# Head stage of a fused two-block model on one core: four score-weight buffers, Fourier products after the first scores, per-head norms on ScalarE, and an earlier split of half of the output weights

## The chip, the cores and the metric

The kernel runs on one core of a Trainium2 chip. The metric is the device time in microseconds (us) of one execution; below it is the median of several. The core's engines run their own instruction streams and wait for one another on semaphores: TensorE (PE, matrix products), VectorE (DVE), ScalarE (ACT), GpSimd (POOL) and SyncE (SP), which here issues all DMA transfers. All arithmetic is fp32 in result; the large products are done three times on rounded halves (high x high, high x low, low x high).

## The reference

A hybrid block of depth 2 (mixers and a feed-forward net, 256 rows of 1024) is followed by a second block: modulation by a conditioning vector, a mixer with four mLSTM heads (512 columns) and a Fourier mix (the other 512), an output projection, and a hierarchical mixture of 16 experts. The change is in the mixer of the second block. Cut to it:

```python
q, k, v, act, z, u = mixer_features(h)           # h @ w_in, short conv, 4x4 headwise maps
for each head and direction (forward, backward):
    b = cumsum(log_sigmoid(f_gate)); m_t = running max
    s = (q @ k.T) * exp(log decay + input gate - m_t)      # masked, chunks of 128
    h += (s @ v) / maximum(abs(sum(s)), exp(-m_t))
hn = (h - mean) * rsqrt(var + eps)               # per head, 128 columns
m = (hn * norm_w + skip * act) * silu(z)
f = real(fft2(u)) @ w_fourier                    # per group of 128
x = x + gate1 * rmsnorm(concat(m, f) @ w_out)
h2 = modulate(rmsnorm(x), shift2, scale2)
x = x + gate2 * rmsnorm(moe(h2))                 # router, 2 of 16 experts per row
```

## The kernel before, in words

Every engine's order of work is written out by hand; `sec` holds the order in which results take the eight PSUM banks, with `room` (wait until the bank is free), `done`, `ready` (wait until the result is there), `moved` and `arrived`. A result can take its bank only when the one ahead of it in that bank has been moved, so the bank list (`second_banks`) also orders work across engines.

The mixer of the second block runs so. TensorE makes twelve qkv products (`qkv0` to `qkv11`, one bank each of four, L1190); ScalarE copies two of three (L1704), VectorE the third (L2279). Then the gates (L1197), `u` (the Fourier input, L752 to L754), and meanwhile VectorE's scans (cumulative sums and maxima of the gates, L2336 to L2346). The Fourier mix is `fp` (a cosine/sine product, L743), a copy, `fy` (the product with `w_m`, L1231 and L1233), and sums and differences of `fy` on VectorE (L2351 to L2353) into `yT[:, 4:8]`. The gate rows are transposed (`rT`, L1240); ScalarE copies them (`rcol`, `emn`). Per head h: TensorE broadcasts the maxima (`rb`, L1251) and makes the scores (`qk`, L1257); ScalarE makes the weights `E` by eight exponentials (L1788); GpSimd masks the four diagonal blocks (L2765); VectorE multiplies scores and weights (`weigh`, L2363); TensorE multiplies by v (`o{h}0` and `o{h}1` for the two directions, L743); VectorE normalises and adds (`combine`, L2376 to L2384). `E` has two buffers, by h % 2, and there is one bank for each direction's result.

Then the heads are normed: statistics (L2396), `root` on GpSimd (L2687), the norm (L2403), transposes (`hT`, L1310), a scaled copy (L1805), skip and gate (L2407, L2409), and the split of the result into high and low halves (`y_h`, `y_l`). The output projection (`out_proj2`, 96 products) takes the Fourier half first (k = 4 to 7) and the head half after it. Its weights arrive in m slots 1 (k = 4 to 7) and 0; ScalarE rounds them to the high halves (L1797, L1800) and GpSimd subtracts (`rest_of_out`, L2757). `rc` is a row constant of the router (L743 with 20 columns); VectorE adds the bias (`b_all`, L2448) ahead of `gated_add`, which brings the projection into x (L2422, L2427). After the router the experts run in passes over 96 weight pieces of 1 MiB (each expert has six) that SP loads into places (`ring_half`): ten after `o31`, four after `out_half`, then as places come free (L700). `unread` products (L760) are products whose result nobody reads.

## Time and profile before

| | |
|---|---|
| median of 3 runs | 1002.79 us (1001.38 to 1002.86) |
| the profiled execution: its time, its span | 1003.33 us, 1001.6 us |
| busy in the span: PE, DVE, ACT, POOL | 96%, 64%, 38%, 7% |
| DMA over the span | 251.90 MB, mean 251 GB/s |
| chain that ended last, by engine | PE 90%, DMA 3%, DVE 2%, ACT 2%, POOL 1%, issue 1% |
| chain, last lines | experts' products L1432 10% and L1448 6% |
| granted PE clock, mean of the span | 0.986 |

A page of the profile is one execution; times count from the start of its span, and the 1.7 us between span and time lie around it. "Granted clock" is 1.00 at 2.4 GHz and 0.50 at 1.2 GHz. The busy share of PE says little here: its instructions are pipelined and it is busy in nearly every slice. The mixer stage whose order changes lies between 667 and 765 us, the expert passes from 779 us on.

### The profile page before, as it was taken

To read this page: it belongs to the slowest core of one execution; us is meant where nothing else is said; L and a number is where in the kernel's file an instruction comes from. 1 tells how busy PE (TensorE), PEld (TensorE's weight loads), DVE (VectorE), ACT (ScalarE), POOL (GpSimd) and SP (SyncE) were. 2 spreads that over 40 slices of the span, in tenths; PEclk is the share of its full clock that TensorE was granted. 3 is DMA by queue.
4 is the path that set the end of the run, shared out by engine and by line. 5 is a ranking of instruction groups with operands and counts; after the bars stand their busy time and mean duration, and the time that the engine had idled before them with its cause. 6 is when DMAs were issued, how large, how long until landed. Compare 5 with 4: busy or idle time off the path is not lost.

```text
span 1001.6 us, 14566 instructions
## 1 busy us (share of the span) xinstructions
PE 961.2 (96%) x5798; PEld 750.2 (75%) x5798; DVE 636.5 (64%) x1255; ACT 376.7 (38%) x587; POOL 68.8 (7%) x111
## 2 busy tenths in 40 slices
PE   8999999999999999999999999999988999999983
PEld 7868889999999968879999999985777344444431
DVE  6898679888766689769889856664565711111112
ACT  6233634343533214643534354543823231211111
POOL 0002000000000002000100000200551000000000
PEclk9999999999999999999999999999999999999997
DMA  9723385757461640577787656321169999999992
GB/s 361 304 85 148 113 327 207 297 215 288 168 243 54 247 173 18 235 285 283 280 359 280 275 180 261 126 89 42 43 282 422 383 418 383 420 422 421 400 421 100
DMA packets 30441, 251.90 MB, mean 251 GB/s; under 512 B 3888, under 2 KB 4144, under 8 KB 6064
## 3 DMA queue, kind: packets, MB, share of 16 engines
q1 hardware_dynamic: 30384, 251.14, 63.1%
q8 instruction: 35, 0.57, 0.2%
q14 instruction: 22, 0.18, 0.0%
HBM read 250.08 MB, written 1.05 MB: 251 GB/s over the span
## 4 chain that ended last, share of the span: by engine, by line
PE 90%; DMA 3%; DVE 2%; ACT 2%; issue 1%; POOL 1%; SPq 0%; DVEq 0%; POOLq 0%
PE bank L752 18%; PE bank L753 18%; PE bank L754 18%; PE bank L1432 10%; PE bank L743 9%; PE bank L1448 6%; DMA blocks_w<-in_experts 2%; PE bank L1403 1%; PE bank L1385 1%; PE bank L772 1%; PE bank L1190 1%; DMA kwi_w<-in_w_in 1%; PE bank L812 1%; ACT m L1788 1%; PE bank L760 0%
## 5 line engine op out<-in xcount | busy, mean ns | idle before, releaser
L752 PE MATMUL bank<-h_h,fw_h 128*128 128x256 f32 x704 | 195.5, 278 | 1.4 <-issue 1.4
L754 PE MATMUL bank<-h_h,fw_l 128*128 128x256 f32 x704 | 195.3, 277 | 0.0
L753 PE MATMUL bank<-h_l,fw_h 128*128 128x256 f32 x704 | 195.2, 277 | 0.0
L2191 DVE TENSOR_TENSOR fw_l<-blocks_w,fw_h 128x1024 fp32r<-128x1024 f32 x132 | 156.3, 1219 | 3.3 <-ACT fw_h L1628 3.3
L752 PEld LDWEIGHTS bank<-h_h,fw_h 128*128 128x128 f32 x704 | 132.3, 188 | 4.4 <-issue 2.6
L753 PEld LDWEIGHTS bank<-h_l,fw_h 128*128 128x128 f32 x704 | 132.4, 188 | 1.7
L754 PEld LDWEIGHTS bank<-h_h,fw_l 128*128 128x128 f32 x704 | 132.3, 188 | 0.0
L1628 ACT ACTIVATE fw_h<-blocks_w 128x1024 fp32r<-128x1024 f32 x132 | 129.7, 1049 | 4.7 <-DMA blocks_w<-in_ffn 4.7
L1656 ACT ACTIVATE acts<-bank 128x256 f32<-128x256 f32 x44 | 16.9, 384 | 195.6 <-PE bank L754 195.6
L2234 DVE SCALAR_TENSOR_TENSOR m<-m,scratch 128x512 f32<-128x512 f32 x128 | 90.2, 746 | 0.0
L752 PE MATMUL bank<-fw_h,a 128*128 128x512 f32 x176 | 69.3, 394 | 0.0
L753 PE MATMUL bank<-fw_l,a 128*128 128x512 f32 x176 | 69.3, 394 | 0.0
L754 PE MATMUL bank<-fw_h,a 128*128 128x512 f32 x176 | 69.2, 393 | 0.0
L2535 DVE TENSOR_TENSOR const<-const,bank 128x512 f32<-128x512 f32 x8 | 5.5, 686 | 84.3 <-PE bank L1432 84.3
L2215 DVE TENSOR_TENSOR acts<-acts,bank 128x256 f32<-128x256 f32 x44 | 18.5, 419 | 59.4 <-ACT acts L1656 59.4
L2543 DVE SCALAR_TENSOR_TENSOR y<-bank,scratch,y 128x512 fp32r<-128x512 f32 x16 | 12.0, 751 | 62.1 <-ACT y L1899 62.1
L2018 DVE SCALAR_TENSOR_TENSOR scratch<-scratch,prm 128x256 f32<-128x256 f32 x120 | 50.2, 478 | 0.0
L1432 PE MATMUL bank<-blocks_w,scratch 128*64 128x512 f32 (+2 forms) x184 | 49.3, 594 | 0.0
L1432 PE MATMUL bank<-m,scratch 128*64 128x512 f32 (+1 forms) x216 | 48.9, 593 | 0.0
L743 PE MATMUL bank<-acts,blocks_w 128*128 128x256 f32 x192 | 41.8, 379 | 0.0
L743 PEld LDWEIGHTS bank<-acts,blocks_w 128*128 128x128 f32 x192 | 36.5, 190 | 5.8 <-issue 1.0
L754 PEld LDWEIGHTS bank<-fw_h,a 128*128 128x128 f32 x176 | 33.1, 188 | 7.4
(421 smaller groups left out, 1859.6 us busy)
## 6 DMA issues: line engine op xcount, KB each, us to landing
blocks_w<-in_ffn SPq DMA_DIRECT2D x22, 2048.0 KB, 7.9
m<-in_experts SPq DMA_DIRECT2D x40, 1024.0 KB, 12.2
blocks_w<-in_experts SPq DMA_DIRECT2D x33, 1024.0 KB, 9.4
m<-in_w_ada SPq DMA_DIRECT2D x24, 1024.0 KB, 8.7
m<-in_w_in SPq DMA_DIRECT2D x11, 2048.0 KB, 9.5
blocks_w<-in_ffn SPq DMA_DIRECT2D x22, 1024.0 KB, 4.9
m<-in_w_out SPq DMA_DIRECT2D x6, 2048.0 KB, 7.5
extra<-in_experts SPq DMA_DIRECT2D x12, 1024.0 KB, 10.9
```

The costliest lines, as they stand in the source:

```text
L743: ins = pe.matmul(out_, lhsT, rhs, start=first and n == 0, stop=last and n == len(pairs) - 1, skip_group_check=not (first and last))
L752: pe.matmul(out_, xh, wh, start=first and i == 0, stop=False, skip_group_check=True)
L753: pe.matmul(out_, xh, wl, start=False, stop=False, skip_group_check=True)
L754: ins = pe.matmul(out_, xl, wh, start=False, stop=last and i == n - 1, skip_group_check=True)
L1432: ins = pe.matmul(to(name)[rows, :], xg[:, p % 2, k, rows], weights(p, kind, h, e)[:, (k - 4 * h) * 512:(k - 4 * h + 1) * 512], start=k == ...
L1448: ins = pe.matmul(to(f"eD{p}{c}")[rows, :], hidden_t[:, j, rows], weights(p, 2, h, e)[:, (j - 2 * h) * D + c * 512:(j - 2 * h) * D + (c + ...
L1628: act.activation(fw_h[:, 1 - slot, at], blocks_w[:, slot, at], ACT.Copy).then_inc(ffn_hi, 1)
L1656: act.activation(sga[:, j, :], to(f"gu{j}")[:, 0:T], ACT.Silu).then_inc(silu_ready, 1)
L2018: ins = dve.scalar_tensor_tensor(conv[:, g, :], shifted, c, conv[:, g, :], ALU.mult, ALU.add)
L2191: dve.tensor_tensor(fw_l[:, slot, at], blocks_w[:, slot, at], f32(fw_h[:, 1 - slot, at]), ALU.subtract)\
L2215: dve.tensor_tensor(sga[:, j, :], sga[:, j, :], to(f"gu{j}")[:, T:2 * T], ALU.mult).then_inc(a_step, 1)
L2234: dve.scalar_tensor_tensor(part, w[:, k * 512:(k + 1) * 512], cs[:, c, row:row + 1], part, ALU.mult, ALU.add)\
```

## The change

1. ScalarE rounds w_out's slot 1 between the qkv copies (into `wo_c`, on top of `extra`) and waits for that slot's load first; GpSimd makes the four low halves at once.
2. The `fy` products move behind the scores of heads 0 and 1. Their banks change from 6, 7 to 4, 5. ScalarE copies all of `fy` to SBUF (`f_all`), and VectorE forms sums and differences later, from SBUF, between heads (`fourier_sums`).
3. `E` has four buffers, one per head, in m slots 2 and 3; the order of products over the heads is written out.
4. Statistics, root and norm are done per head; the norm itself is an ACTIVATE with scale and bias on ScalarE (`head_norm`), with a `shift` made by VectorE.
5. The Fourier half of the projection is cut into results 0, 1 and 2, 3 with the transposes of the heads between them.
6. `rc` was 8 products on TensorE in mid-projection; now VectorE multiplies and reduces (`rc_sum`), and one product behind the projection adds over the partitions.
7. Places of the expert ring: `extra` comes behind the halves of blocks_w, m2, m3 and m1 instead of first.

```diff
-    for p in range(2):
-        b.add(6 + p, f"fy{p}")
     b.add(5, "rT")
+    for p in range(2):
+        b.add(4 + p, f"fy{p}")
...
-        E = Region(m[:, 2, :], 4096).take(2, 2, 4, T)
+        E = [Region(m[:, s, :], 4096, 2048 * n).take(2, 4, T) for s in (2, 3) for n in range(2)]
-        ring_half = [extra[:, n, :] for n in range(EXTRA)]
-        ring_half += [r[:, h * 2048:(h + 1) * 2048] for r in ring for h in range(2)]
+        ring_half = [r[:, h * 2048:(h + 1) * 2048] for r in ring for h in range(2)]
+        ring_half[-2:-2] = [extra[:, n, :] for n in range(EXTRA)]
...
 # TensorE
-            head_scores(0)
-            for h in range(MH):
-                if h + 1 < MH:
-                    head_scores(h + 1)
-                head_values(h)
+            for h in range(2):
+                head_rows(h)
+                head_scores(h)
+            fourier_rows()
+            head_rows(2)
+            head_values(0)
+            head_scores(2)
+            head_rows(3)
+            head_values(1)
+            head_scores(3)
+            head_values(2)
+            head_values(3)
...
-            pe.wait_ge(wo_lo, 5)
-            ins = out_proj2((4, 5, 6, 7), True, False)
-            ins.then_inc(out_half, 1)
-            for p in range(2):
-                pe.wait_ge(hn_ready, 1)
...
-            sec.done(chain(to("rc")[:, 0:NG + NE], [(modc[:, 2, k, 0:1].to_broadcast([P, P]), w_rt[:, k, :]) for k in range(KD)]), "rc")
-            pe.wait_ge(wo_lo, 9)
+            pe.wait_ge(wo_lo, 5)
+            out_proj2((4, 5, 6, 7), True, False, (0,))
+            head_columns(0)
+            out_proj2((4, 5, 6, 7), True, False, (1, 2))
+            head_columns(1)
+            out_proj2((4, 5, 6, 7), True, False, (3,)).then_inc(out_half, 1)
             for h in range(0, MH, 2):
+                pe.wait_ge(wo_lo, 7 + h)
                 pe.wait_ge(y_lo, h + 2)
                 out_proj2((h, h + 1), False, h + 2 == MH)
+            pe.wait_ge(rc_ready, 1)
+            sec.room(pe, "rc")
+            sec.done(pe.matmul(to("rc")[:, 0:NG + NE], const[:, K_ONES:K_ONES + P], rc_sum, start=True, stop=True), "rc")
...
 # ScalarE
+            act.wait_ge(m_in[1], M01 + 32)
             for n in range(12):
                 if n % 3 < 2:
                     copy(f"qkv{n}", qkvT[:, n % 3, n // 3, :], to(f"qkv{n}")[:, :])
+                else:
+                    act.activation(wo_c[:, n // 3, :], m[:, 1, n // 3 * D:(n // 3 + 1) * D], ACT.Copy).then_inc(wo_hi, 1)
...
+            def head_norm(h):
+                act.wait_ge(shift_ready, h + 1)
+                for t in range(NT):
+                    n = t * MH + h
+                    part = h_rows[:, t, h * DH:(h + 1) * DH]
+                    ins = act.activation(part, part, ACT.Identity, scale=rstd[:, n:n + 1], bias=shift[:, n:n + 1])
+                ins.then_inc(hn_ready, 1)
+            head_weights(0)
+            head_weights(1)
+            for p in range(2):
+                sec.ready(act, f"fy{p}")
+                ins = act.activation(f_all[:, 2 * p:2 * p + 2, :], to(f"fy{p}")[:, :].rearrange("p (g t) -> p g t", g=2), ACT.Copy)
+                sec.moved(ins, f"fy{p}")
+            head_weights(2)
+            act.wait_ge(m_in[0], M01 + 32)
+            rounded_out((0, 1))
+            head_weights(3)
+            act.wait_ge(fy_summed, 1)
+            act.activation(fy_h[:, :, :], yT[:, 4:8, :], ACT.Copy).then_inc(fy_hi, 1)
+            head_norm(0)
+            rounded_out((2, 3))
+            head_norm(1)
+            head_norm(2)
...
 # VectorE
+            def head_stats(h):
+                for t in range(NT):
+                    n = t * MH + h
+                    S.then(dve.bn_stats(bst[:, n, :], h_rows[:, t, h * DH:(h + 1) * DH]))
+                    ins = dve.bn_aggr(bag[:, n, :], bst[:, n, :])
+                ins.then_inc(h_var, 1)
...
             weigh(0)
-            for h in range(MH):
-                if h + 1 < MH:
-                    weigh(h + 1)
-                combine(h)
+            weigh(1)
+            combine(0)
+            head_stats(0)
+            fourier_sums()
+            weigh(2)
+            combine(1)
+            head_stats(1)
+            head_shift(0)
+            weigh(3)
+            combine(2)
+            head_stats(2)
+            head_shift(1)
+            combine(3)
+            head_stats(3)
+            head_shift(2)
+            head_results(0)
+            head_shift(3)
+            head_results(1)
...
 # GpSimd
+            for n in range(4):
+                rest_of_out(n)
...
+            for h in range(MH):
+                masked_weights(h)
+            head_root(0)
+            pool.wait_ge(fy_hi, 1)
+            pool.tensor_tensor(y_l[:, 4:8, :], yT[:, 4:8, :], f32(fy_h[:, :, :]), ALU.subtract).then_inc(wo_lo, 1)
+            rest_of_out(4)
+            head_root(1)
+            rest_of_out(5)
+            head_root(2)
+            head_root(3)
+            rest_of_out(6)
+            rest_of_out(7)
```

**TensorE at the first heads.** The rows before, from the last Fourier products (L1231, L1233) over the transposes of the gate rows (L1240, L1242) to the broadcasts (L1251), scores (L1257) and value chains (L743):

```order
L1231 MATMUL bank<-scratch 128x129
L1233 MATMUL bank<-scratch 128x127
L1240 MATMUL bank<-const,blocks_w 128x36 x4
L1242 MATMUL bank<-const,blocks_w 128x36 x2
L1251 MATMUL bank<-blocks_w,const 128x256 x2
L1257 MATMUL bank<-blocks_w 128x256 x4
L1251 MATMUL bank<-blocks_w,const 128x256 x2
L1257 MATMUL bank<-blocks_w 128x256 x4
```

And the changed kernel's, where L1232 and L1234 are the transposes, L1257 the broadcasts, L1266 the scores, L1246 and L1248 the Fourier products:

```order
L1232 MATMUL bank<-const,blocks_w 128x36 x4
L1234 MATMUL bank<-const,blocks_w 128x36 x2
L1257 MATMUL bank<-blocks_w,const 128x256 x2
L1266 MATMUL bank<-blocks_w 128x256 x4
L1257 MATMUL bank<-blocks_w,const 128x256 x2
L1266 MATMUL bank<-blocks_w 128x256 x4
L1246 MATMUL bank<-scratch 128x129
L1248 MATMUL bank<-scratch 128x127
L1246 MATMUL bank<-scratch 128x129
L1248 MATMUL bank<-scratch 128x127
L1246 MATMUL bank<-scratch 128x129
L1248 MATMUL bank<-scratch 128x127
```

One more pair of L1246 and L1248 follows, then the broadcast of head 2 and the values of head 0. The eight Fourier products moved from ahead of the transposes to behind the scores of head 1.

**VectorE between heads.** Before, between the combining of two heads (L2384 ends one, L2376 begins the next) there is only a weighing (L2363):

```order
L2384 SCALAR_TENSOR_TENSOR scratch<-bank,scratch 128x128 x2
L2363 SCALAR_TENSOR_TENSOR m<-bank,m 128x512 x4
L2376 TENSOR_TENSOR scratch<-bank,scratch 128x2
L2377 SCALAR_TENSOR_TENSOR scratch<-bank,scratch 128x2
L2378 RECIPROCAL scratch<-scratch 128x2
L2382 TENSOR_SCALAR scratch<-bank,scratch 128x128 x2
L2376 TENSOR_TENSOR scratch<-bank,scratch 128x2
```

Changed, behind the combining of head 0 (L2419 is its last line) come statistics (L2427, L2428) and the Fourier sums (L2442 to L2444) ahead of the weighing of head 2 (L2398):

```order
L2419 SCALAR_TENSOR_TENSOR scratch<-bank,scratch 128x128 x2
L2427 BN_STATS scratch<-scratch 128x6
L2428 BN_AGGR scratch<-scratch 128x2
L2427 BN_STATS scratch<-scratch 128x6
L2428 BN_AGGR scratch<-scratch 128x2
L2442 COPY acts<-scratch 128x4
L2443 TENSOR_TENSOR acts<-scratch 128x2x127
L2444 TENSOR_TENSOR acts<-scratch 128x2x127
L2442 COPY acts<-scratch 128x4
L2443 TENSOR_TENSOR acts<-scratch 128x2x127
L2444 TENSOR_TENSOR acts<-scratch 128x2x127
L2398 SCALAR_TENSOR_TENSOR m<-bank,m 128x512 x4
```

The statistics stood behind all heads and the Fourier sums ahead of all; both now stand in the row between the heads.

**TensorE at rc.** Before, behind the Fourier half of the projection, stand the transposes of the heads (L1310) and rc (L743 with 20 columns), and then the head half begins:

```order
L1310 MATMUL bank<-const,scratch 128x128 x8
L743 MATMUL bank<-scratch 128x20 x8
L752 MATMUL bank<-wo_a,y_h 128x512
L753 MATMUL bank<-w_l,y_h 128x512
L754 MATMUL bank<-wo_a,y_l 128x512
```

Changed, the end of the head half and what follows it (L1340 is rc, L764 the unread products, L1354 the transposes of x):

```order
L756 MATMUL bank<-wo_b,y_h 128x512
L757 MATMUL bank<-w_l,y_h 128x512
L758 MATMUL bank<-wo_b,y_l 128x512
L1340 MATMUL bank<-scratch,const 128x20
L764 MATMUL bank<-const 128x256 x5
```

Eight 20-column products in mid-projection became one behind its end.

## Rows read from the trace of the kernel before

**Rows 1.** the chain that ended last: start us, us, what

```profile
960.98 21.19 DMA blocks_w<-in_experts
```

**Rows 2.** SyncE's DMA issues: start us, us, engine line op

```profile
733.03 0.81 SPq L700 DMA_DIRECT2D extra<-in_experts  x2
...
782.67 0.80 SPq L700 DMA_DIRECT2D extra<-in_experts  x2
```

**Rows 3.** windows of the whole core: engines busy, clock, DMA share, GB/s

```profile
780.00:785.00 5.00, 5.00 (x26) 1.61 (x24) 4.41 (x20) 1.40 (x2) 0.00 (x0) 1.00 0.64 215
...
790.00:800.00 10.00, 8.21 (x34) 3.03 (x32) 4.71 (x16) 1.31 (x3) 0.00 (x0) 0.83 1.01 424
...
820.00:840.00 20.00, 20.00 (x95) 11.11 (x95) 2.75 (x12) 9.44 (x14) 0.00 (x0) 1.00 0.95 373
```

**Rows 4.** the source line L680, w_out's loads, with landing times

```profile
L680 SPq DMA_DIRECT2D m<-in_w_out x2: 328/328/328, 667.4 to 697.3; - x2
...
DMA to landing us min/median/max: 7.3/7.4/7.6
```

**Rows 5.** timeline of ScalarE: start us, us, engine line op [idle before]

```profile
673.32 1.67 ACT L1704 ACTIVATE blocks_w<-bank 128x512 f32<-128x512 f32 x3
...
705.93 5.51 ACT L1788 ACTIVATE m<-bank,scratch 128x256 f32<-128x256 f32 x16
...
712.16 4.00 ACT L1797 ACTIVATE w_l<-m 128x1024 fp32r<-128x1024 f32 x4
```

**Rows 6.** timeline of TensorE, mixer and output projection

```profile
670.76 10.47 PE L1190 MATMUL bank<-scratch,m 128*128 128x512 f32 x24
682.21 2.78 PE L1197 MATMUL bank<-blocks_w,m 128*32 128x512 f32 x24 [0.98 <-DVE blocks_w L2279]
...
701.55 0.39 PE L1231 MATMUL bank<-scratch 128*128 128x129 f32 x2
...
703.48 0.43 PE L1240 MATMUL bank<-const,blocks_w 36*128 36x36 f32 x4
...
732.76 0.48 PE L752 MATMUL bank<-w_l,fy_h 128*128 128x512 f32 x1
...
744.88 1.86 PE L743 MATMUL bank<-scratch 128*128 128x20 f32 x16
748.37 0.63 PE L752 MATMUL bank<-wo_a,y_h 128*128 128x512 f32 x1 [1.63 <-DVE y_l L2413]
...
752.09 0.39 PE L752 MATMUL bank<-wo_a,y_h 128*128 128x512 f32 x1
...
760.86 0.40 PE L754 MATMUL bank<-wo_b,y_l 128*128 128x512 f32 x1
```

**Rows 7.** timeline of GpSimd, two rests of w_out

```profile
728.11 4.66 POOL L2757 TENSOR_TENSOR w_l<-m,wo_a 128x1024 fp32r<-128x1024 f32 x2
```

**Rows 8.** timeline of VectorE, mixer to the gated add

```profile
704.08 0.41 DVE L2352 TENSOR_TENSOR acts<-bank,scratch 128x254 f32<-128x254 f32 x1
...
709.94 2.48 DVE L2363 SCALAR_TENSOR_TENSOR m<-bank,m 128x512 f32<-128x512 f32 x4 [5.12 <-POOL m L2765]
...
723.03 0.15 DVE L2376 TENSOR_TENSOR scratch<-bank,scratch 128x2 f32<-128x2 f32 x1
...
725.90 2.48 DVE L2363 SCALAR_TENSOR_TENSOR m<-bank,m 128x512 f32<-128x512 f32 x4 [0.45 <-DVE scratch L2384]
...
734.39 0.29 DVE L2396 BATCH_NORM_STATS2 scratch<-scratch 128x6 f32<-128x128 f32 x1
...
737.18 0.27 DVE L2396 BATCH_NORM_STATS2 scratch<-scratch 128x6 f32<-128x128 f32 x1
...
760.53 1.41 DVE L2422 SCALAR_TENSOR_TENSOR scratch<-bank,rstd,scratch 128x512 f32<-128x512 f32 x2 [7.25 <-POOL rstd L2687]
```

**Rows 9.** timelines of GpSimd and VectorE, layer 0

```profile
83.67 1.78 POOL L2717 TENSOR_TENSOR blocks_w<-blocks_w,scratch 128x256 f32<-128x256 f32 x1
...
83.66 1.21 DVE L1975 TENSOR_TENSOR w_l<-m,w_l 128x1024 fp32r<-128x1024 f32 x1
```

More of the change, by code:

```diff
@@ L435, in build @@
         ft_at = again.at
-        f_odd = again.take(4, T)
+        f_all = again.take(4, T)
         w_rt = again.take(KD, NG + NE)
@@ L439, in build @@
         bst, bag = again.take(8, 6), again.take(8, 2)
+        shift = again.take(2 * MH)
         emn, rcol = again.take(NT, ROWS), again.take(4, ROWS)
@@ L462, in build @@
         slot_w = again.take(TURNS)
+        rc_sum = again.take(NG + NE)
         cs, modc = keep.take(KD, 2), keep.take(4, KD, 2)
@@ L1244, in _, with fourier_rows, head_rows @@
             sec.done(ins, "rT")
-            def head_scores(h):
+            def fourier_rows():
+                for n in range(2):
+                    sec.arrived(pe, f"wm{n}")
+                for p in range(2):
+                    sec.arrived(pe, f"fp{p}")
+                    sec.room(pe, f"fy{p}")
+                    for g in range(2):
+                        pe.matmul(to(f"fy{p}")[:, g * T:g * T + FREQ], w_m[:, 0, 2 * p + g, :], fP[:, 2 * p + g, 0:FREQ],
+                                  start=True, stop=True)
+                        ins = pe.matmul(to(f"fy{p}")[:, g * T + FREQ:(g + 1) * T], w_m[:, 1, 2 * p + g, :],
+                                        fP[:, 2 * p + g, FREQ:], start=True, stop=True)
+                    sec.done(ins, f"fy{p}")
+            def head_rows(h):
                 sec.room(pe, f"rb{h}")
@@ L1807, in _ @@
                 sec.moved(ins, f"hT{p}")
[L1808 to L1810 removed]
+                for h in (2 * p, 2 * p + 1):
+                    act.wait_ge(y_ready, h + 1)
+                    act.activation(y_h[:, 4 + h, :], yT[:, h, :], ACT.Copy).then_inc(y_hi, 1)
             def result_squares(name, squares):
@@ new lines, in fourier_sums @@
+            def fourier_sums():
+                for p in range(2):
+                    sec.arrived(dve, f"fy{p}")
+                    rows, parts = yT[:, 4 + 2 * p:6 + 2 * p, :], f_all[:, 2 * p:2 * p + 2, :]
+                    even, odd = parts[:, :, 1:FREQ - 1], parts[:, :, FREQ:]
+                    dve.tensor_copy(rows[:, :, 0:FREQ:FREQ - 1], parts[:, :, 0:FREQ:FREQ - 1])
+                    dve.tensor_tensor(rows[:, :, 1:FREQ - 1], even, odd, ALU.add)
+                    ins = dve.tensor_tensor(rows[:, :, T - 1:FREQ - 1:-1], even, odd, ALU.subtract)
+                ins.then_inc(fy_summed, 1)
```

130 lines of the change are left out of this document (49 added, 81 removed).

## The prediction

> **What bounds the kernel now.** I read, in this order, the chain that ended last, the issues and windows of the transfers, and the timelines of the four engines between 667 and 764 us. The chain's tail is [rows 1]: the last expert piece takes 21.19 us to land, at 982.2 us. So the end looks like transfers. But their stream has holes. Its 96 pieces of 1 MiB start at 733.03 [rows 2]; 19 go before anything is consumed, at 1.05 MB / 424 GB/s = 2.47 us each, so with some 1.3 us of latency they are through at about 781.3, while SP issues the next only at 782.67, when pass 0 has read its first half [rows 2]. [Rows 3] show the hole: 215 GB/s in 780 to 785, worth 5 x (1 - 215/424) = 2.45 us, and 373 GB/s in 820 to 840, worth 2.4 us, where SP waits for places again. Both are closed by TensorE's progress. So if the expert passes start b earlier and the first issue comes a earlier, the end moves by b while b - a stays below 4.85 us.
>
> What starts the passes is the second block's mixer and the router behind it, where TensorE, VectorE and ScalarE wait for one another. There lies the change.
>
> **The front: w_out's upper half (a loss).** ScalarE now waits for slot 1 of w_out ahead of the first qkv copy. Its load is issued at 667.4 and takes 7.3 to 7.6 us [rows 4], so it lands at 674.8; before, that copy started at 673.32 [rows 5]. TensorE's fifth product needs the bank that it frees. A copy's pitch is 1.67/3 = 0.56, so the bank is free at 675.45; a product (two records) takes 10.47/12 = 0.87 us [rows 6], so it would have started at 674.25 and now starts at 675.5. Behind it is all of TensorE's work. The four roundings of 1.0 us (4.00 for four, [rows 5]) stand between the copies; stepping through the twelve banks TensorE then keeps its pace to 682.4, and the gates start at 683.45 against 682.21 [rows 6]: **+1.25 us**, kept all the way. GpSimd takes the four rests (2.33 us each, [rows 7]) from 677 to 687, where it was idle, and its eight small memsets fit before 705.
>
> **Fourier behind the scores.** Eight products from 701.55 to 703.48 stood ahead of the rT transposes [rows 6], and two ScalarE copies ahead of rcol. Now rT follows the fp products: 701.55 + 1.25 = 702.8. From rT to the exponentials of head 0 were 705.93 - 703.48 = 2.45 us [rows 5, 6] and from there to VectorE's first weighing 709.94 - 705.93 = 4.0 [rows 8]. So the weighing starts at 709.25 against 709.94.
>
> **The heads: VectorE becomes the limit.** With four E buffers ScalarE and GpSimd run ahead and VectorE's gaps close; in exchange it gets the sums and the statistics between the heads. From [rows 8]: a weighing 2.48; combining a head 725.45 - 723.03 = 2.42 (725.90 less the 0.45 of idle); a pair of statistics (737.18 - 734.39)/7 = 0.40, 0.8 per head; four Fourier sums at 0.41, with two tiny copies 1.7; a shift 0.17, like the smallest instructions there. To the point at which the last chain of head 3 may start (combine 2 done) these are 4 weighings, 3 combines, 2 statistics, the sums, one shift and 0.5 of small waits: 9.9 + 7.3 + 1.6 + 1.7 + 0.2 + 0.5 = 21.2, so 730.45. That chain takes 1.65 (half of the 3.3 of a head), and the output projection starts at 732.1 against 732.76 [rows 6]: **-0.7 us**, front included. The first expert issue moves with it: a = 0.7. So the 1.25 in front and the 3.5 of work put between the heads eat nearly all that the buffers and the moved products give here.
>
> **The output projection: the gain.** Before, from 732.76 to the end of the last product (760.86 + 0.23) are 28.3 us [rows 6]: 96 products at 0.233 = 22.4, eight transposes 0.87, then the 8 thin rc products (16 records, 744.88 to 746.74), a wait of 1.63 for the rest of y, and nine products at 0.41 instead of 0.233 between 748.37 and 752.09, which lose 1.62. The last three, 5.1 us, leave this place. Is something else late instead? The transposes of heads 0 and 1 want norm 1 (731.5, needed at 734.9). Those of 2 and 3 want norm 3: combine 3 is done at 733.4, the statistics at 734.2, results 0 and 1 occupy VectorE until 738.9, then shift 3 and ScalarE's two norms, needed at 740.9. Such a norm of 128 columns costs more than nothing and less than the 1.0 of a 1024-column rounding [rows 5]; I take 0.3, near the 0.34 of the 256-column exponentials (5.51/16); two of 1.0 would come 0.1 late. y_lo of heads 2 and 3 is there at 745, needed at 749.8; GpSimd's last rest at 740.2, needed at 749.8. So the projection takes 96 x 0.233 + 0.9 = 23.3 us and ends at 755.4, 5.7 before the 761.1 of now: **-5.0 us** in this stretch.
>
> **rc now blocks (a loss).** rc is one product behind the projection, and the first gated_add stands behind b_all, which waits for it. Before, the gated_add started at 760.53, on the root from GpSimd [rows 8]; 5.7 earlier would be 754.8. With rc landing at 755.7 and b_all's 0.2 it starts at 755.95: **+1.1 us**. The chain of x, squares and rounding follows it, so b = 4.6. The stream allows it: b - a = 3.9, of which 2.45 come out of the first hole and 1.45 out of the second. The sum: -0.7 - 5.0 + 1.1 = **-4.6 us**. The profiled execution took 1003.33 with a span of 1001.6; that gives 998.7 for a profiled one. The median of the runs shown, 1002.79, is 0.5 lower: **998.2 us**.
>
> **The clock.** TensorE fell to its lower level, 1.2 GHz, behind the thin rc products and the 1.63 us wait (products of 0.63 us) and was back at 752.09 [rows 6]. I count that 1.6 as gone: dense products now run from 710 on, and the largest wait I find is 2.2 us ahead of head 3's first chain. The Trainium skill, "TensorE: Matmul & The Clock Gate", section "Part 1: The HAM clock gate", says that idleness throttles and sustained activity releases; the fall behind the thin stretch agrees.
>
> **Rivals.** (1) The stream takes the bound: the slow 820 to 840 is traffic, not slack. Then the end moves only by a + 2.45 = 3.15, to 999.6. For it: the last piece waits 21 us in the queue [rows 1]; against: SP issues nothing while it waits for a place. (2) The clock falls in the dense part, behind the 2.2 us wait: 1.6 come back, 999.8. (3) The reverse: the other slow stretch, 0.83 in 790 to 800 us [rows 3], vanishes too; it is worth 1.7: 996.5. (4) VectorE and GpSimd hold each other. In [rows 9] a GpSimd TENSOR_TENSOR of 256 columns took 1.78 us beside a VectorE one with two such inputs, where 1024 columns take 2.33 [rows 7]. The changed kernel puts results 0 and 1 (736.2 to 738.9) beside GpSimd's last two rests (735.5 to 740.2). If VectorE is held to their end, shift 3 comes at 742.9, norm 3 at 743.6, and TensorE waits 2.7 us: the gain is 1.9, 1000.9. Against it: in [rows 9] GpSimd was held, and VectorE kept 1.21 us for 1024 columns. The rule stands in the Trainium skill, "GPSIMD Engine Reference", section "1. Specifications": the SBUF interfaces are shared with VectorE, with contention when VectorE reads two SBUF inputs or uses both ports. (5) Slower: the load of w_out's slot 1. ScalarE's wait for it stands ahead of all else, and each us after 674.8 is paid in full. Landing 12 us after issue eats the gain; at 14 us the time is above 1004.8, slower. Nothing else is in the queue when it is issued and both such loads took 7.3 to 7.6, so this is remote. (6) Nothing happens: more work between the heads and rc eat it all, 1002.
>
> **How the numbers follow.** Differences within 0.2%, 2 us, cannot be told from none. Forecast 0.50 (its own range 997.2 to 999.2), (1) 0.10, (2) 0.12, (3) 0.10, (4) 0.08, (5) 0.04, (6) 0.06. The range leaves (5) and (6) out and has room for (3) and (4): 996.0 to 1001.2. Faster means below 1000.8: the forecast and (1) to (3): 0.82. Same: (4) and (6), 0.14 less a little: 0.13; slower 0.05.
>
> **What would show it.** Right: ScalarE waits 1.5 us before the first qkv copy and the gates start 1.2 later; VectorE is almost without a gap from 709 to 734; the projection runs in 23.3 us at the full clock; VectorE waits for rc and the first gated_add starts near 756; 780 to 785 runs at the full rate. Wrong: a slow stretch inside the projection, a wait of TensorE for norm 3, or an end that moves by another amount than the start of the expert products.

## The result: 0.24% slower

The changed kernel takes 1003.83 us (median of 19 runs, 1001.66 to 1009.03), the kernel before, on the same chip, 1001.83 us (19 runs). The ratio is 1.0024, with a 95% interval of 1.0013 to 1.0035: slower, by 2.4 us where 4.6 less was forecast (the two medians differ by 2.0). The profiled execution took 1004.8 us (span 1002.7, granted clock 0.986). Some 0.35 us of the loss lies outside the span: time less span is 2.06 us in the median of the 19 runs, 1.7 before. The prediction had no term for that, and no run here shows its cause.

In this execution all that lies ahead of the change came 2 us earlier than in that of before: w_out's load is issued at 665.40 against 667.38. That is no work of the change: the execution of before had a granted clock of 0.98 over its first 100 us, this one 1.00. So I count from that issue (L684 is L680 of before; most lines move by 4 to 67). Line pairs: L1194 is L1190, L1201 is L1197, L747 is L743, L756 to L758 are L752 to L754, L1724 is L1704.

**The front**, against [rows 5, 6]. Timelines of ScalarE and of TensorE:

```profile
672.87 1.08 ACT L1724 ACTIVATE blocks_w<-bank 128x512 f32<-128x512 f32 x2 [1.43 <-DMA m<-in_w_out]
...
680.33 1.05 ACT L1781 ACTIVATE wo_c<-m 128x1024 fp32r<-128x1024 f32 x1
```

```profile
673.52 7.13 PE L1194 MATMUL bank<-scratch,m 128*128 128x512 f32 x16 [1.14 <-ACT blocks_w L1724]
681.63 2.78 PE L1201 MATMUL bank<-blocks_w,m 128*32 128x512 f32 x24 [0.98 <-DVE blocks_w L2322]
```

ScalarE waits 1.43 us for the load. The gates start 681.63 - 665.40 = 16.23 us after its issue, before 682.21 - 667.38 = 14.83: +1.40, where +1.25 was said.

**The heads and the first slow stretch.** TensorE, in place of the rows from 732.76 on in [rows 6]:

```profile
721.31 3.29 PE L747 MATMUL bank<-blocks_w,m 128*128 128x129 f32 x28
727.47 5.00 PE L747 MATMUL bank<-blocks_w,m 128*128 128x129 f32 x28 [2.87 <-DVE scratch L2417]
732.16 0.54 PE L756 MATMUL bank<-wo_c,fy_h 128*128 128x512 f32 x1
...
743.89 0.66 PE L1324 MATMUL bank<-const,scratch 128*128 128x128 f32 x4 [2.66 <-ACT scratch L1823]
...
757.99 0.40 PE L758 MATMUL bank<-wo_b,y_l 128*128 128x512 f32 x1
```

Ahead of head 3's products TensorE waits 2.87 us; the same 28 products then take 5.00 instead of 3.29 us. The projection starts at 732.16, 66.76 after the load's issue (before 65.38), and the last product's 0.23 us are through at 758.22, 26.1 us later, with a wait of 2.66 us at the transposes of heads 2 and 3.

**Why the norm of head 3 is late.** GpSimd and VectorE over the same 5 us:

```profile
735.88 4.93 POOL L2821 TENSOR_TENSOR w_l<-m,wo_b 128x1024 fp32r<-128x1024 f32 x2
```

```profile
736.59 1.96 DVE L2451 SCALAR_TENSOR_TENSOR scratch<-scratch,prm 128x256 f32<-128x256 f32 x1 [1.83 <-ACT scratch L1848]
738.59 2.51 DVE L2453 TENSOR_TENSOR acts<-scratch,acts 128x256 f32<-128x256 f32 x1
741.02 0.47 DVE L2451 SCALAR_TENSOR_TENSOR scratch<-scratch,prm 128x256 f32<-128x256 f32 x1
741.53 0.42 DVE L2453 TENSOR_TENSOR acts<-scratch,acts 128x256 f32<-128x256 f32 x1
...
758.55 0.18 DVE L2515 TENSOR_TENSOR scratch<-bank,scratch 128x20 f32<-128x20 f32 x1 [7.32 <-PE bank L1340]
758.64 1.40 DVE L2486 SCALAR_TENSOR_TENSOR scratch<-bank,rstd,scratch 128x512 f32<-128x512 f32 x2
...
762.48 1.28 DVE L2491 TENSOR_TENSOR x<-x,scratch 128x512 f32<-128x512 f32 x2
```

The first result takes 1.96 and 2.51 us, the next, of the same shape, 0.47 and 0.42. GpSimd's two rests (subtractions that make low halves of w_out) of 2.46 us end at 738.3 and 740.8; each of the two long VectorE instructions ends 0.2 to 0.3 us behind one of them. The two rows at 758 answer to 760.53 in [rows 8]: the gated add now waits for rc. GpSimd's root was ready earlier:

```profile
757.07 0.55 POOL L2755 TENSOR_TENSOR rstd<-ms,half 128x1 f32<-128x1 f32 x1
...
762.62 1.19 POOL L2754 TENSOR_SCALAR ms<-ss 128x1 f32<-128x1 f32 x1 [2.22 <-ACT scratch L1869]
```

757.07 + 0.55 = 757.62 against 758.64: +1.0 for rc. The second row is a one-column instruction that takes 1.19 us where its neighbours take 0.19: it ends with the two additions to x of the row at 762.48 (both inputs in SBUF; they end at 763.76), and they lie there because the two gated adds now run back to back. TensorE pays for it behind:

```profile
767.35 0.40 PE L1372 MATMUL bank<-scratch 128*128 128x20 f32 x2 [2.19 <-ACT scratch L1724]
...
768.97 2.92 PE L764 MATMUL bank<-const 128*128 128x256 f32 x8
773.67 2.05 PE L764 MATMUL bank<-const 128*128 128x256 f32 x4
...
779.90 10.52 PE L1452 MATMUL bank<-blocks_w,scratch 128*64 128x512 f32 x48
```

It waits 2.19 us; then eight unread products take 2.92 us (1.97 before the change) and four take 2.05 (1.11 before). Windows of 5 us (columns as in [rows 3]):

```profile
725.00:730.00 5.00, 2.53 (x18) 2.56 (x19) 4.58 (x21) 2.00 (x3) 4.64 (x6) 0.89 0.02 5
730.00:735.00 5.00, 5.00 (x24) 4.52 (x24) 2.67 (x13) 0.71 (x3) 0.79 (x2) 0.77 0.32 80
...
770.00:775.00 5.00, 5.00 (x18) 4.46 (x17) 4.28 (x19) 0.24 (x1) 0.00 (x0) 0.50 1.01 423
775.00:780.00 5.00, 5.00 (x36) 4.69 (x37) 4.48 (x26) 2.81 (x6) 0.00 (x0) 0.83 1.01 424
795.00:800.00 5.00, 4.07 (x16) 1.63 (x16) 3.17 (x12) 1.31 (x3) 0.00 (x0) 0.72 1.02 428
```

The window's length times what the clock lacks is the most that a slow stretch can cost: (0.11 + 0.23) x 5 = 1.7 us at head 3, (0.50 + 0.17) x 5 = 3.35 in the router, twice the usual one, and about 1.7 at 795, as before. At head 3 all of it is paid (5.00 instead of 3.29 us). In the router it is less, since TensorE also waits there: below it comes to 2.1. The change took away the stretch at 748 and brought one like it at head 3 and one of twice the size in the router.

**The stream.** SyncE's issues and windows, against [rows 2, 3]:

```profile
732.50 2.98 SPq L704 DMA_DIRECT2D blocks_w<-in_experts  x6
...
783.60 9.11 SPq L704 DMA_DIRECT2D blocks_w<-in_experts  x6
```

```profile
780.00:785.00 5.00, 5.00 (x24) 1.68 (x26) 4.34 (x22) 2.31 (x4) 0.00 (x0) 1.00 0.41 133
```

The hole is larger (133 GB/s), since pass 0 came later. The chain's tail is the old one: `961.94 21.67 DMA blocks_w<-in_experts` in place of [rows 1].

### The profile page after: what moved, and what is told of

The parts are those of the page before. It is cut to its first block, busy times and chain, and to the rows that moved or that the text cites. A ratio compares the mean times of both kernels' runs of the same rounds, so it can differ in the third digit from the quotient of the medians.

```text
span 1002.7 us, 14558 instructions
## 1 busy us (share of the span) xinstructions
PE 961.1 (96%) x5784; PEld 749.8 (75%) x5784; DVE 639.7 (64%) x1253; ACT 380.2 (38%) x595; POOL 71.9 (7%) x123
## 4 chain that ended last, share of the span: by engine, by line
PE 88%; DMA 4%; DVE 3%; ACT 2%; issue 1%; POOL 1%; SPq 0%; DVEq 0%; POOLq 0%
PE bank L756 18%; PE bank L758 18%; PE bank L757 18%; PE bank L1452 10%; PE bank L747 8%; PE bank L1468 6%; DMA blocks_w<-in_experts 2%; PE bank L1423 1%; PE bank L1405 1%; PE bank L776 1%; DMA kwi_w<-in_w_in 1%; PE bank L764 1%; DMA m<-in_w_out 1%; PE bank L816 1%; DVE m L2398 1%
## 5 line engine op out<-in xcount | busy, mean ns | idle before, releaser
L756 PE MATMUL bank<-h_h,fw_h 128*128 128x256 f32 x704 | 195.2, 277 | 1.4 <-issue 1.4
L758 PE MATMUL bank<-h_h,fw_l 128*128 128x256 f32 x704 | 195.0, 277 | 0.0
L756 PEld LDWEIGHTS bank<-h_h,fw_h 128*128 128x128 f32 x704 | 132.2, 188 | 4.4 <-issue 2.6
L758 PEld LDWEIGHTS bank<-h_h,fw_l 128*128 128x128 f32 x704 | 132.3, 188 | 0.0
L756 PE MATMUL bank<-fw_h,a 128*128 128x512 f32 x176 | 69.3, 394 | 0.0
L758 PE MATMUL bank<-fw_h,a 128*128 128x512 f32 x176 | 69.1, 393 | 0.0
L1452 PE MATMUL bank<-m,scratch 128*64 128x512 f32 (+1 forms) x240 | 66.3, 593 | 0.0
L1468 PE MATMUL bank<-blocks_w,const 128*64 128x512 f32 (+2 forms) x128 | 43.2, 686 | 4.4 <-DMA blocks_w<-in_experts 4.4
L1452 PE MATMUL bank<-blocks_w,scratch 128*64 128x512 f32 (+2 forms) x152 | 46.1, 594 | 0.0
L1452 PEld LDWEIGHTS bank<-m,scratch 128*64 128x64 f32 (+1 forms) x240 | 22.2, 131 | 30.1 <-issue 29.3
L747 PE MATMUL bank<-acts,blocks_w 128*128 128x256 f32 x192 | 41.8, 379 | 0.0
## 6 DMA issues: line engine op xcount, KB each, us to landing
extra<-in_experts SPq DMA_DIRECT2D x10, 1024.0 KB, 12.9
```

The costliest lines, as they stand in the source:

```text
L747: ins = pe.matmul(out_, lhsT, rhs, start=first and n == 0, stop=last and n == len(pairs) - 1, skip_group_check=not (first and last))
L756: pe.matmul(out_, xh, wh, start=first and i == 0, stop=False, skip_group_check=True)
L758: ins = pe.matmul(out_, xl, wh, start=False, stop=last and i == n - 1, skip_group_check=True)
L1452: ins = pe.matmul(to(name)[rows, :], xg[:, p % 2, k, rows], weights(p, kind, h, e)[:, (k - 4 * h) * 512:(k - 4 * h + 1) * 512], start=k == ...
L1468: ins = pe.matmul(to(f"eD{p}{c}")[rows, :], hidden_t[:, j, rows], weights(p, 2, h, e)[:, (j - 2 * h) * D + c * 512:(j - 2 * h) * D + (c + ...
```

## The experiments

The common table. All are the changed kernel with edits, except the first two rows. "Add" is the start of the first gated add, "expert" that of the first expert product, both counted from the issue of w_out's load; "slow" is what the windows from 700 to 835 us say the clock lacked, with the place (the most that it can have cost); "clock" is the mean granted clock of the span, averaged over all runs of the kernel.

| kernel | ratio to before | add | expert | between | slow, us | clock |
|---|---|---|---|---|---|---|
| before | 1 | 93.15 | 111.60 | 18.45 | 1.7 at 748, 1.7 at 795 | 0.9899, 0.9887 |
| changed | 1.0024 (1.0013-1.0035) | 93.24 | 114.50 | 21.26 | 1.7 at 730, 3.4 router, 1.7 at 795 | 0.9872 |
| e1_rests | 1.0006 (0.9990-1.0022) | 90.90 | 111.21 | 20.31 | 1.7 router, 1.7 at 795 | 0.9865 |
| e2_rc | 0.9998 (0.9988-1.0009) | 92.72 | 112.84 | 20.12 | 1.7 at 730, 1.7 router | 0.9899 |
| e3_fill | 1.0014 (1.0001-1.0027) | 93.12 | 113.41 | 20.29 | 1.7 at 745, 1.7 router | 0.9882 |
| e4_front | 1.0007 (0.9994-1.0020) | 91.78 | 111.12 | 19.34 | 1.7 at 742 | 0.9878 |
| e5_all | 0.9963 (0.9948-0.9977) | 90.23 | 108.84 | 18.61 | 1.7 at 723 | 0.9902 |
| e6_two | 0.9960 (0.9945-0.9975) | 91.86 | 110.47 | 18.61 | 1.7 at 730 | 0.9913 |
| e7_three | 0.9947 (0.9931-0.9962) | 90.49 | 109.10 | 18.61 | 1.7 at 730 | 0.9922 |
| e8_dose3 | 1.0062 (1.0039-1.0084) | 96.09 | 117.62 | 21.53 | 3.4 at 745, 3.4 router | 0.9845 |
| e11_late | 1.0003 (0.9992-1.0014) | 88.68 | 111.33 | 22.65 | 5.1 router, 1.7 at 795 | 0.9859 |
| e9_no_rc | 1.0004 (0.9987-1.0020) | 89.65 | 112.36 | 22.71 | 1.7 at 725, 5.1 router | 0.9859 |
| e12_three_again | 0.9961 (0.9949-0.9973) | 88.85 | 107.31 | 18.46 | 1.7 at 723 | 0.9913 |
| e10_late_three | 0.9936 (0.9918-0.9954) | 86.88 | 105.49 | 18.61 | none | 0.9918 |

The ratio, with its 95% interval, and the last column are over all runs (6 to 19 of each kernel), the other columns are of one execution each, and where the clock falls differs between executions of one kernel (e7_three and e12_three_again are the same). The kernel before has two clocks, from the chips of the experiments (63 runs on two of them, 11 on the third); for its 19 runs beside the changed kernel none is on record. Against the changed kernel a difference of two ratios is certain to some 1.5 to 2.5 us only: of the single edits below, e2_rc (2.6), e11_late (2.1) and e8_dose3 (3.8 slower) are clear of that, e1_rests (1.8), e3_fill (1.0) and e4_front (1.7) are not by themselves, and what they show rests on their rows.

One thing stands in the last column that no single profile can show. The seven kernels in which rc comes last and GpSimd's root is held (changed, e1, e3, e4, e8, e9, e11) have clocks of 0.9845 to 0.9882, the seven others 0.9887 to 0.9922. A thousandth of the span is 1 us.

**e1_rests: GpSimd's last four rests earlier.**

```diff
-            for h in range(MH):
+            for h in range(3):
                 masked_weights(h)
+            rest_of_out(4)
+            rest_of_out(5)
+            masked_weights(3)
             head_root(0)
...
-            rest_of_out(4)
             head_root(1)
-            rest_of_out(5)
-            head_root(2)
-            head_root(3)
             rest_of_out(6)
             rest_of_out(7)
+            head_root(2)
+            head_root(3)
```

(and TensorE's first wait for `wo_lo` counts to 7 instead of 5.)

> The changed kernel with GpSimd's four later rests of w_out moved: two into its idle time between the masks of heads 2 and 3, two ahead of the root of head 2, so that none runs beside VectorE's results of heads 0 and 1. Theory A (VectorE is held by GpSimd there): the first two result instructions take 0.48 and 0.42 us instead of 1.96 and 2.51, TensorE's wait of 2.66 us ahead of the second transposes falls below 0.3, and the time falls by 2 to 2.7 us against the changed kernel. Rival S (the expert stream binds, because its first issue hardly moved, 732.5 against 733.0): the wait goes, the time stays within 0.5 us. Rival F (the loss is made in front, by the wait for w_out): the same, no gain.

1.8 us off the changed kernel, a little under the forecast of 2 to 2.7. Results 0 and 1 take 0.48 and 0.42 us, TensorE waits for no norm, and the projection runs from 733.12 to 756.25, where rc starts: 23.1 us, as good as the 23.3 that were predicted. But heads 2 and 3 get their products 2.6 and 2.2 us later than in the changed kernel: part of the cure is paid back. Head 3's mask, behind the early rests, ends only 0.3 us later. What is late is VectorE: the first two early rests hold its Fourier sums, which stand ahead of the weighing of head 2. Of e1_rests, GpSimd and VectorE:

```profile
714.44 4.67 POOL L2821 TENSOR_TENSOR w_l<-m,wo_a 128x1024 fp32r<-128x1024 f32 x2
```

```profile
716.04 0.78 DVE L2442 COPY acts<-scratch 128x4 f32<-128x4 f32 x1
716.74 2.65 DVE L2443 TENSOR_TENSOR acts<-scratch 128x254 f32<-128x254 f32 x1
```

In the changed kernel these two take 0.14 and 0.41 us. So the edit did not remove the hold; it moved it to a place where it costs less.

**e2_rc: rc between the last two parts of the projection.**

```diff
+                if h == 2:
+                    pe.wait_ge(rc_ready, 1)
+                    sec.room(pe, "rc")
+                    sec.done(pe.matmul(to("rc")[:, 0:NG + NE], const[:, K_ONES:K_ONES + P], rc_sum, start=True, stop=True), "rc")
                 out_proj2((h, h + 1), False, h + 2 == MH)
...
-            pe.wait_ge(rc_ready, 1)
-            sec.room(pe, "rc")
-            sec.done(pe.matmul(to("rc")[:, 0:NG + NE], const[:, K_ONES:K_ONES + P], rc_sum, start=True, stop=True), "rc")
```

> The changed kernel with the one rc product moved from behind the output projection to between its last two parts, where its input has been ready for over 1 us. Theory A (rc delays the gated add, and the two gated adds then run back to back and hold GpSimd's small root instruction for 1.0 us): the gated add starts right behind GpSimd's root, 1.0 earlier, the root instruction takes 0.19 us, and the time falls by 1 to 2 us against the changed kernel. Rival S: no change of the end. Rival F: no change beyond 1 us.

2.6 us off, more than the 1.0 that the add waited and more than the 1 to 2 that were expected. Where the rest comes from, GpSimd's timeline shows (e2_rc):

```profile
764.22 0.19 POOL L2755 TENSOR_SCALAR ms<-ss 128x1 f32<-128x1 f32 x1 [0.69 <-ACT scratch L1870]
```

and VectorE:

```profile
760.23 1.41 DVE L2487 SCALAR_TENSOR_TENSOR scratch<-bank,rstd,scratch 128x512 f32<-128x512 f32 x2 [4.70 <-POOL rstd L2756]
...
763.56 1.41 DVE L2487 SCALAR_TENSOR_TENSOR scratch<-bank,rstd,scratch 128x512 f32<-128x512 f32 x2 [0.72 <-POOL rstd L2756]
```

The adds are apart again, each behind its own root; the one-column instruction takes 0.19, and TensorE's wait ahead of the router is 0.74 instead of 2.19 us. Over all runs the clock is 0.9899, that of the kernel before, instead of 0.9872.

**e3_fill: six unread products in TensorE's wait ahead of head 3.**

```diff
             head_values(2)
+            sec.room(pe, "hT0")
+            unread(bank[6], 6)
             head_values(3)
```

> The changed kernel with six unread products in TensorE's 2.9 us wait ahead of head 3's values. Theory A (the clock falls because TensorE waits there, and the 28 products behind it take 5.0 instead of 3.4 us): the granted clock stays at 1.00 in 728 to 734, the 28 products take 3.4, the output projection starts 1.6 earlier, and the time falls by 0.5 to 1.6 us (part of it may be lost again in the wait for the norm of head 3, since VectorE's part is not moved). Rival (the clock's fall has to do with something else, or comes in any case): the 28 products still take about 5.0 us, or another stretch is slow instead, and the time is the same or up to 0.5 longer.

1.0 off, inside the forecast but not clear of the noise: the stretch at head 3 is gone, but a new one follows the wait of 2.66 us for the norm (clock 0.89 and 0.77 in 740 to 750). That the filling kept the clock up at head 3 is not shown by one profile: e4_front, e8_dose3, e11_late and e10_late_three kept 1.00 there behind 2.87 to 2.89 us that nothing filled.

**e4_front: ScalarE waits for w_out behind the ninth qkv slot.**

```diff
-            act.wait_ge(m_in[1], M01 + 32)
             for n in range(12):
...
-                else:
-                    act.activation(wo_c[:, n // 3, :], m[:, 1, n // 3 * D:(n // 3 + 1) * D], ACT.Copy).then_inc(wo_hi, 1)
+                if n == 8:
+                    act.wait_ge(m_in[1], M01 + 32)
+                    rounded_early(0)
+            rounded_early(1)
+            rounded_early(2)
             copy("gates", rr, to("gates")[:, :])
+            rounded_early(3)
```

(`rounded_early(j)` is the same rounding of quarter j.)

> The changed kernel with ScalarE's wait for w_out moved from ahead of the first qkv copy to behind the sixth, and three of the four roundings behind the qkv copies. Theory A (the wait costs 1.2 to 1.4 us, which all of the mixer inherits): the gates start 1.0 to 1.3 us earlier relative to the load's issue, and the time falls by 1.0 to 1.3. Rival F says the loss of the change is here: 2 us or more. Rival S: nothing.

1.7 off (1.0 to 1.3 expected). The gates start 680.35 - 665.53 = 14.82 us after the load's issue, as before the change.

**e5_all, e6_two, e7_three: the edits together.** e5_all has all four, e6_two has e1_rests and e2_rc, e7_three those and e4_front.

> All four edits together on the changed kernel: GpSimd's four late rests of w_out ahead of the last two norms, the rc product inside the output projection, six unread products in TensorE's wait ahead of head 3, and ScalarE's wait for w_out behind its ninth qkv slot. Theory A (four separate losses: VectorE held by GpSimd, the clock's falls, the late rc that brings the gated adds and GpSimd's next root together, the wait in front): the losses add up. Alone the edits gave 1.8, 2.6, 1.0 and 1.7 us off the changed kernel, 7.1 together, so the ratio to the kernel before goes from 1.0024 to about 0.9955 (997.2 us); the projection takes 23.3 us, the first expert product comes 4 to 5 us earlier after the load of w_out than before the change, and no stretch below full clock lies between 720 and 780 us. Rival S (the stream of expert weights binds once the passes start earlier): at most the earlier first issue and 2.45 us, so no better than 0.9975. Rival C (the clock falls about as often whatever the waits): each fall costs 1.7 us, so 0.9975 to 0.999.

> Two of the edits: the rests of w_out ahead of the last two norms and the rc product inside the projection; ScalarE's early wait and TensorE's bare wait ahead of head 3 stay. Theory A: 1.8 + 2.6 = 4.4 us off the changed kernel, ratio 0.998 (999.7 us); in the profile the norm of heads 2 and 3 is not waited for, and GpSimd's last root is not held. Rival C: a clock fall takes 1.7 of it back, 0.9995. If the two edits cured the same loss, not two, the ratio stays at 0.9998 to 1.0006.

> As before with ScalarE's wait for w_out behind its ninth qkv slot too, but without the six unread products. Theory A: 1.4 to 1.7 us less than the kernel with two edits, 0.9963 (998.0 us). Rival S: the front only shifts everything, the first expert issue with it, so it comes through whatever binds: no difference expected here. Rival C: the wait ahead of head 3 stays at 2.3 to 2.9 us and the clock falls behind it, 0.998; then the six unread products are worth 1.7.

All beat the kernel before, e6_two by more than the sum said (0.998) and e7_three by as much or a little more (0.9947 against 0.9963; its repeat below has 0.9961): with the root free, the router lost no clock in any of them, while alone each edit still had a slow stretch there or at the norm. e5_all reached its time (0.9963 against 0.9955) but not what was forecast for the profile: the first expert product came 2.8 us earlier than before the change, not 4 to 5, and a slow stretch was left at 723. The wait in front, taken away again, is worth 1.0 us between e6_two and e7_three, where 1.4 to 1.7 was expected. The six unread products do not help, by these runs (e5_all 999.14 us, e7_three 997.91 on the same chip): in e5_all the clock fell behind head 2's wait of 2.58 us already, the products of head 2 took 4.73 us, and the unread ones then stood in head 3's way, whose products started at 729.91 against 728.55 of e7_three.

**e8_dose3: one rest more beside the results.**

```diff
             head_root(1)
-            rest_of_out(5)
             head_root(2)
             head_root(3)
+            rest_of_out(5)
             rest_of_out(6)
             rest_of_out(7)
```

> A dose more of the suspected cost: one more of GpSimd's rests (the sixth) stands behind the last root, so three of them, 7.3 us, lie beside VectorE's results 0 and 1 instead of two. Theory A (each VectorE instruction with two SBUF inputs there ends only when GpSimd's rest in flight has ended): the third instruction is held too, TensorE's wait for the norm of heads 2 and 3 grows from 2.66 to about 4.8 us, the time by 2.2 us, ratio 1.0046. Rival W (VectorE was late there by something else, and GpSimd's rests only stood beside it): the wait stays at 2.7 and the ratio at 1.0024.

As theory A has it in the rows, and somewhat more in the time: 1.0062 (its interval holds the 1.0046 that were forecast). Of e8_dose3, GpSimd, VectorE and TensorE:

```profile
734.40 2.40 POOL L2821 TENSOR_TENSOR w_l<-m,wo_a 128x1024 fp32r<-128x1024 f32 x1
736.75 5.07 POOL L2821 TENSOR_TENSOR w_l<-m,wo_b 128x1024 fp32r<-128x1024 f32 x2
```

```profile
735.11 1.96 DVE L2451 SCALAR_TENSOR_TENSOR scratch<-scratch,prm 128x256 f32<-128x256 f32 x1 [1.83 <-ACT scratch L1848]
737.11 2.51 DVE L2453 TENSOR_TENSOR acts<-scratch,acts 128x256 f32<-128x256 f32 x1
739.54 2.56 DVE L2451 SCALAR_TENSOR_TENSOR scratch<-scratch,prm 128x256 f32<-128x256 f32 x1
742.13 0.43 DVE L2453 TENSOR_TENSOR acts<-scratch,acts 128x256 f32<-128x256 f32 x1
```

```profile
744.51 1.12 PE L1324 MATMUL bank<-const,scratch 128*128 128x128 f32 x4 [4.75 <-ACT scratch L1823]
```

With three rests in flight three instructions are held, and the wait is 4.75 us. Behind it the clock is 0.53 in 745 to 750, 2.4 us (the rest of the table's 3.4 falls into the wait itself); in exchange this execution lost nothing at head 3.

**e11_late: the last two rests behind the last shift, nothing else.**

```diff
+            pool.wait_ge(shift_ready, 4)
             rest_of_out(6)
             rest_of_out(7)
```

> The changed kernel with one wait more: GpSimd starts its last two rests of w_out only when VectorE has put out the last shift of the heads, so that they no longer lie beside results 0 and 1; all else, the early heads too, stays as it was changed. Theory A (VectorE is held by GpSimd's rest in flight): results 0 and 1 take 0.48 and 0.42 us again, TensorE's wait of 2.66 us for the norm of heads 2 and 3 goes, and the time falls by about 2.3 us although GpSimd works later: ratio 1.0000. Rival W (early rests help by something else than the hold, by freeing GpSimd for the roots): no gain, 1.0024, or a loss, since the rests end later.

2.1 us off. The add comes at 88.68, 4.6 us earlier than in the changed kernel: 2.66 of the wait and 1.7 of the clock at head 3, which did not fall here although the wait ahead of it is the same 2.87. The router gave much of it back: 22.65 us there. Rests that are late gain as much here as early ones do (2.1 and 1.8 us), so nothing speaks for a gain of early rests other than through the hold.

**e9_no_rc: e7_three without the rc edit; e12_three_again: e7_three once more, on the chip of e9_no_rc.**

> The best kernel so far (early rests, rc inside the projection, ScalarE's wait behind the ninth slot) without its rc edit. Theory A: the late rc brings the two gated adds together and GpSimd's next root under them; the root's first instruction takes 1.19 us instead of 0.19, TensorE waits 2.2 us instead of 0.74 ahead of the router, and the clock falls there once more: 1.0 + 0.5 + 1.7, so about 3 us above the kernel with all three (ratio 0.9977 where that has 0.9947). Rival R (the fall in the router has nothing to do with it): 1.3 us above, 0.996.

> The kernel with the three edits (early rests, rc inside the projection, ScalarE's wait behind the ninth slot) once more, to stand beside the others of this call on the same chip: 0.9947, inside 0.9931 to 0.9962, if it was no chance.

4.0 us between them (1001.65 and 997.65), more than the 3 of theory A, far from the 1.3 of rival R. The held root is back, the wait of 2.19 too, and the router takes 22.71 us instead of 18.46. Nothing but the place of rc differs between the two kernels, and over all their runs (12 and 10) the clock is 0.9859 against 0.9913, up to 5.4 us of the span: so it is shown that the late rc costs clock, and that this is most of its price. That it does so through the longer wait ahead of the router fits the rows, but no run changed that wait alone. Of the seven kernels with that wait (changed, e1, e3, e4, e8, e9, e11) six lost 1.7 to 5.1 us of clock in the router; of the seven with 0.74 (before, e2, e5, e6, e7, e10, e12) one did, e2_rc, 1.7. The last column of the table says the same of all runs. e4_front shows the held root's own price without the clock: 19.34 - 18.61 = 0.7 us.

**e10_late_three: late rests, rc in the projection, ScalarE's wait behind the ninth slot.**

> The kernel with three edits, but with the last two rests late (behind VectorE's last shift) and the first two where the change had them, instead of all early. Theory A: early rests put 0.6 us on head 2's weights, which late ones save; so 0.5 us better than the kernel with three edits, 0.9942, if the clock behaves alike. Rival: VectorE's results 2 and 3 now lie beside the rests, are held, and the last part of the projection waits for y_lo: 1 to 2 us worse, 0.996 to 0.997.

The best, and by more than expected: 995.41 us, 0.64% faster than the kernel before (95%: 0.46% to 0.82%), and 2.2 us below e12_three_again; the early rests cost the heads 2.2 to 2.6 us through the held Fourier sums (e1_rests), not the 0.6 that I had put down. The clock has no part in it (0.9918 and 0.9913 over all runs); that this one profile shows no slow stretch from 700 to 835 is luck. VectorE's result 2 is held by the last rest (1.91 us), but its low halves are still there in time. Windows of e10_late_three:

```profile
780.00:785.00 5.00, 5.00 (x26) 1.72 (x24) 3.08 (x13) 0.46 (x1) 0.00 (x0) 1.00 1.02 429
...
790.00:800.00 10.00, 9.20 (x44) 2.92 (x42) 8.36 (x34) 1.76 (x3) 0.00 (x0) 1.00 1.02 423
...
820.00:840.00 20.00, 20.00 (x96) 8.10 (x96) 2.75 (x12) 4.10 (x7) 0.00 (x0) 1.00 1.02 422
```

Both holes of the stream are closed. Its first expert product comes 6.1 us earlier than before the change, its end (993.4 - 667.23 = 926.2 against 934.2) 8.0 us earlier, some 1.7 of it the slow stretch at 795 that is missing. Rival S and the prediction's rival 1, by which the end moves by no more than a + 2.45 (here 1.6, the first expert issue at 731.30, and 2.45, so 4.0), fall: over all runs the gain is 6.4 us (95%: 4.6 to 8.2).

## Why the prediction was wrong

**What failed is the pricing of "The output projection: the gain", of "The clock" and of "rc now blocks"**: -5.0 us, "I count that 1.6 as gone", and "so b = 4.6". The removals were right; left out were what came in their place, GpSimd's hold on VectorE (2.66 us), new slow stretches (1.7 at head 3) and the second effect of the late rc (2.8).

- **Front, +1.25:** right (+1.40), and avoidable (e4_front).
- **Heads to the projection's start, -0.7:** measured +1.4 in the profiled execution, of which 1.7 is the clock behind head 3's wait; at full speed it is -0.3 (e11_late: 730.94 - 665.82 = 65.12 against 65.38). VectorE was the limit, as said.
- **The projection, 23.3 us:** right where nothing stands in its way (e1_rests, e11_late). In the changed kernel 26.1. The missing 2.66 is rival 4, at the price it was given, 2.7, but a chance of 0.08. The reason against it was [rows 9], where GpSimd was the held one. That row shows one order only: there VectorE started at 83.66, GpSimd at 83.67 (too close to say by itself who was first; GpSimd ended at 85.45, 0.6 us behind VectorE's end at 84.87); here GpSimd had started 0.7 us ahead. e8_dose3 (one rest more, one instruction more held) and e11_late (no rest there, none held) show it by dose, and e1_rests at another place. The Trainium skill, "SBUF — State Buffer", section "SBUF: two separate sides", says just this: whichever of the two engines starts first gets the shared pair for its whole instruction and the other blocks. The rows agree: 1.96 and 2.51 instead of 0.48 and 0.42, each ended by the end of a rest. The prediction had weighed only the shorter rule of the Trainium skill's "GPSIMD Engine Reference", section "1. Specifications", which does not say who waits.
- **The clock:** rival 2, given 0.12. The largest wait that I had found (2.2 us at head 3) came out as 2.87, and 2.66 (norm) and 2.19 (router) stand beside it. The fall behind the thin rc products and 1.63 us went, and others came. Behind such waits the clock fell in some executions and not in others: of the fifteen waits of 2.35 to 2.89 us ahead of head 2 or 3 in these profiles seven had a fall behind them, and of the four of 2.66 for the norm two (not in the changed kernel). What is shown is that the late rc costs clock (e9_no_rc against e12_three_again); that the waits themselves are the cause is argued, at the router and at the heads alike.
- **rc, +1.1:** right for the add (+1.0). Its second effect was not in the sum: it makes the two adds run back to back, and GpSimd's next root falls under them and is held 1.0 us. TensorE then waits 2.19 instead of 0.74 us, and behind that the clock falls. That the chain behind the first add "follows it, so b = 4.6" was the step: from the add to the first expert product it is 21.26 instead of 18.45 us, +2.8.
- **The stream:** not put to the test by the changed kernel; in e10_late_three the end still followed at b - a = 4.5, so up to there the 4.85 stand.

The sum by what was measured: -4.6 + 2.7 (hold) + 1.7 (clock at head 3) + 2.8 (from the add on) = +2.6, against +2.4 by the ratio and +2.9 for the first expert product in the profiles; 0.7 of the 2.8 is the held root, 2.1 the slow stretch. This sum is of one pair of executions, and in it the clock is 1.7 + 2.1 less the 1.6 that went, +2.2 of the +2.6. The runs say the same: at 0.9872 the changed kernel's clock lacks 12.9 us over the span (mean of 19 runs), that of the kernel before 10.1 or 11.3 (on other chips), so up to 1.6 to 2.8 us of the loss is clock, and the rest of the change comes to about nothing. What stays open is which of the waits of 2 to 3 us at the heads costs clock in a given execution.

## What to carry over

When GpSimd and VectorE both work on SBUF, lay their instructions out by who starts first: in these runs a long GpSimd instruction held each VectorE instruction with both inputs in SBUF that started behind it, until it ended (1.96 to 2.65 us instead of 0.41 to 0.48), and two VectorE additions held a one-column GpSimd one (1.19 instead of 0.19); put the long ones where the other engine waits anyway, even if that makes them later. Small roots between two engines are the places where 1 us turns into 3. When a change removes one slow stretch of TensorE, list every wait that is left or new, here those of 2.2 to 2.9 us, and keep some chance on each. When two kernels differ by some us, compare the mean clock of all their runs, too.

## What was not expected of the hardware

- The hold spared VectorE's weighing (one input in PSUM): two take 1.27 us, 2.48 for four, the usual rate, beside GpSimd's 1024-column rest. An instruction of 2 columns with both inputs in SBUF took 0.86 us beside GpSimd's 1024-column subtraction for `y_l` (721.45 to 723.81), 0.13 to 0.18 otherwise. Of the changed kernel:

```profile
722.96 0.86 DVE L2434 SCALAR_TENSOR_TENSOR scratch<-scratch,rstd 128x2 f32<-128x2 f32 x1
723.74 1.27 DVE L2398 SCALAR_TENSOR_TENSOR m<-bank,m 128x512 f32<-128x512 f32 x2
```

- Two inputs are not the only case: the copy of four columns in e1_rests, with one input in SBUF, took 0.78 us instead of 0.14 and ended with GpSimd's rest, while the batch statistics just ahead of it, beside the same rest, kept their 0.29 and 0.26.
- What the clock lacks comes in portions of 1.7 us, one to three in a row, at different places in executions of the same kernel.
